# Modulation products in two of the solver's levels, decay columns ahead of the values' transposes

## The diff under test

The eight modulation products leave the end of the head. Four stand in level four of the solver, behind that level's piece of the projections, and four in level five; the sums in bank 0 are started by the first four and ended by the last four. At the beginning of a head the decay columns are transposed ahead of the wait for the previous head's result and of the values' transposes. The load of `x` behind the last modulation load gets a wait for the last `z` projection.

```diff
             load_mod2(HEADS - 1)
+            sp.wait_ge(sem("z_done"), HEADS)
             for t in range(TT):
                 sp.dma_start(x[:, t, :], A["x"][0, t * P:(t + 1) * P, :]).then_inc(sem("x_then_place_8_in"), 16)
...
-                pe.wait_ge(sem("head_done"), h + 1)
-                to_tokens(h, 2, 5)
+                def modulation(half):
+
+                    if half == 0:
+                        pe.wait_ge(sem("raw_ready"), h * 3 + 5)
+                        pe.wait_ge(sem("mod2_w_then_place_13_in"), h * 16 + 16)
+                    for g in range(4):
+                        k = half * 4 + g
+                        last = mm(bank[0][g * 32:g * 32 + 32, :], silu_cb[:, k, :], mod2_w[:, k, :], start=half == 0, stop=half == 1)
+                        if half == 1:
+                            last.then_inc(sem("mod2_done"), 1)
+
                 in_turn(pe, "head_q_ready", h)
                 for d in range(2):
                     for t in range(TT):
                         last = pe.transpose(bank[6 + d][:, tiles[t]], head_q[:, 1, 2 * t + d:2 * t + d + 1].to_broadcast([P, P]), ident[:])
                     last.then_inc(sem("gc_row_done"), 1)
+                pe.wait_ge(sem("head_done"), h + 1)
+                to_tokens(h, 2, 5)
                 fill(0, 0, KD)
...
                         fill(2, lv - 3, lv - 2)
+                    if lv in (4, 5):
+                        modulation(lv - 4)
                     pe.wait_ge(sem("N_ready"), h * 6 + lv)
                     pe.wait_ge(sem("Y_ready"), h * 6 + lv)
...
                     latent_q(3)
-                pe.wait_ge(sem("raw_ready"), h * 3 + 5)
-                pe.wait_ge(sem("mod2_w_then_place_13_in"), h * 16 + 16)
-                for k in range(KD):
-                    g = k % 4
-                    last = mm(bank[0][g * 32:g * 32 + 32, :], silu_cb[:, k, :], mod2_w[:, k, :], start=k < 4, stop=k >= 4)
-                    if k >= 4:
-                        last.then_inc(sem("mod2_done"), 1)
                 if not more:
```

## What the kernel has to compute

```python
mod = jax.nn.silu(c) @ w_mod[l] + b_mod[l]
sh1, sc1, gt1, sh2, sc2, gt2 = jnp.split(mod[:, None, :], N_MOD, axis=-1)
h = rms_norm(x, g_mix[l]) * (1.0 + sc1) + sh1
proj = h @ w_in[l]                       # q, k, v, z of 8 heads, latents, gates
...
# per head, forwards and backwards, in chunks of 64:
gc = jnp.cumsum(g.reshape(b, h, nc, CHUNK), axis=-1)
decay = jnp.where(tril, jnp.exp(jnp.where(tril, diff, 0.0)), 0.0)
lower = jnp.where(strict, jnp.einsum('bhnik,bhnjk->bhnij', k_beta, kc) * decay, 0.0)
t_inv = lax.linalg.triangular_solve(eye + lower, ...)
u = t_inv @ v_beta
w = t_inv @ (k_beta * jnp.exp(gc)[..., None])
def step(state, xs):
    v_new = u_i - w_i @ state
    o_i = qd_i @ state + intra_i @ v_new
    state = state * jnp.exp(gl_i)[..., None, None] + jnp.swapaxes(ks_i, -1, -2) @ v_new
    return state, o_i
...
x = x + gt1 * (merged @ w_out[l])
h = rms_norm(x, g_ffn[l]) * (1.0 + sc2) + sh2
x = x + gt2 * expert_choice_ffn(...)
```

## The kernel as it stood

| | before |
|---|---|
| median of 3 runs | 2677.28 us (2676.2 to 2678.05) |
| the profiled execution's own time | 2677.34 us |
| its span in the profile | 2675.4 us |
| TensorE busy | 2610.0 us (98%) |
| VectorE, ScalarE, GpSimd busy | 1026.1, 850.0, 806.7 us |
| share of TensorE in the chain that ended last | 86% |
| mean granted clock of TensorE | 0.996 of full speed |

### Profiler output for the unedited kernel

The page is one execution under the profiler, slowest core; times in us unless marked ns, Lnnn a source line. Parts: engine busy times, 40 slices in busy tenths (PEclk is TensorE's granted clock), DMA queues, the critical chain, the costliest instruction groups (busy, mean ns, idle before and its releaser), DMA issues.

```text
span 2675.4 us, 35978 instructions
## 1 busy us (share of the span) xinstructions
PE 2610.0 (98%) x14664; PEld 1999.3 (75%) x14664; DVE 1026.1 (38%) x1880; ACT 850.0 (32%) x1483; POOL 806.7 (30%) x643
## 2 busy tenths in 40 slices
PE   7999999999999999999998899999999999999998
PEld 4888888885568885444543897988888987988887
DVE  4676677524322152221222796300011785200012
ACT  3544444423332241000001437322223246322222
POOL 2232333300124320000000442344455433344453
PEclk9999999999999999999999999999999999999999
DMA  7122211311114248999999221332222321232221
GB/s 245 40 76 95 79 63 39 110 61 46 52 37 130 91 167 372 426 426 427 426 426 408 95 80 33 95 95 95 95 95 81 103 70 50 86 102 95 95 95 47
DMA packets 189624, 384.53 MB, mean 144 GB/s; under 512 B 11953, under 2 KB 146997, under 8 KB 163893
## 3 DMA queue, kind: packets, MB, share of 16 engines
q1 hardware_dynamic: 188288, 381.69, 38.4%
q10 hardware_dynamic: 1205, 0.99, 0.1%
HBM read 380.55 MB, written 2.10 MB: 143 GB/s over the span
## 4 chain that ended last, share of the span: by engine, by line
PE 86%; DVE 5%; ACT 3%; DVEq 2%; DMA 1%; issue 1%; SPq 1%; ACTq 0%; POOL 0%
PE bank L1765 14%; PE bank L1770 14%; PE bank L1769 14%; PE bank L2055 12%; PE bank L2002 2%; PE bank L1560 2%; PE bank L1631 1%; PE bank L1622 1%; PE bank L1526 1%; PE bank L1524 1%; PE bank L1525 1%; PE bank L1819 1%; DVE conf L3030 1%; PE bank L1541 1%; PE bank L1836 1%
## 5 line engine op out<-in xcount | busy, mean ns | idle before, releaser
L767 POOL TENSOR_TENSOR w_lo<-ring,w_hi 128x512 fp32r<-128x512 f32 x384 | 522.6, 1393 | 666.8 <-ACT w_hi L817 666.8
L817 ACT ACTIVATE w_hi<-ring 128x2048 fp32r<-128x2048 f32 x96 | 184.0, 1917 | 619.5 <-PE bank L1765 619.5
L1765 PE MATMUL bank<-hT_hi,w_hi 128*128 128x512 f32 (+1 forms) x944 | 356.7, 378 | 8.3 <-DVE hT_lo L2960 6.2
L1770 PE MATMUL bank<-hT_hi,w_lo 128*128 128x512 f32 (+1 forms) x944 | 351.6, 372 | 0.0
L1769 PE MATMUL bank<-hT_lo,w_hi 128*128 128x512 f32 (+1 forms) x944 | 351.3, 372 | 0.0
L1765 PEld LDWEIGHTS bank<-hT_hi,w_hi 128*128 128x128 f32 x944 | 179.0, 190 | 39.9 <-issue 6.1
L1770 PEld LDWEIGHTS bank<-hT_hi,w_lo 128*128 128x128 f32 x944 | 178.8, 189 | 31.0
L1769 PEld LDWEIGHTS bank<-hT_lo,w_hi 128*128 128x128 f32 x944 | 179.0, 190 | 30.1 <-issue 1.0
L3171 DVE TENSOR_TENSOR ffn_hT<-ffn_sg,bank 128x512 f32<-128x512 f32 x44 | 30.2, 687 | 414.8 <-PE bank L1770 414.8
L738 POOL TENSOR_TENSOR solve_S<-l_neg,level_mask 128x512 f32<-128x512 f32 x56 | 80.4, 1442 | 360.3 <-DVE l_neg L2572 343.8
L767 POOL TENSOR_TENSOR w_lo_m<-ring,w_hi_m 128x512 fp32r<-128x512 f32 x64 | 82.4, 1319 | 302.1 <-ACT w_hi_m L817 302.1
(11 more groups left out here) (551 smaller groups left out, 5346.6 us busy)
## 6 DMA issues: line engine op xcount, KB each, us to landing
ring<-in_w_gate SPq DMA_DIRECT2D x56, 1024.0 KB, 7.5
ring<-in_w_down SPq DMA_DIRECT2D x52, 1024.0 KB, 7.0
ring<-in_w_up SPq DMA_DIRECT2D x46, 1024.0 KB, 8.7
place<-in_w_up SPq DMA_DIRECT2D x40, 1024.0 KB, 18.2
place<-in_w_down SPq DMA_DIRECT2D x34, 1024.0 KB, 25.0
ring<-in_w_in SPq DMA_DIRECT2D x33, 1024.0 KB, 5.2
place<-in_w_gate SPq DMA_DIRECT2D x30, 1024.0 KB, 23.9
head_w<-in_w_in SPq DMA_DIRECT2D x32, 512.0 KB, 7.4
```

Source lines behind the costliest of these rows:

```text
L767: last = pool.tensor_tensor(w_lo[m % 2][:, cs], src[:, cs], w_hi[m % 2][:, cs].bitcast(F32), ALU.subtract)
L817: return act.activation(dst, src, ACT.Copy)
L1765: first = mm(dst, a[0], b[0], start=start, stop=False)
L1770: return mm(dst, a[1], b[0], start=False, stop=stop)
```

## On the chip

The kernel needs nearly the same time, 0.32% more.

| | before | after |
|---|---|---|
| median of 6 runs each | 2677.11 us (2675.91 to 2678.05) | 2685.74 us (2683.37 to 2687.31) |
| ratio | | 1.0032, 95% interval 1.0022 to 1.0042 |
| the profiled execution's own time | 2677.34 us | 2683.37 us |
| its span | 2675.4 us | 2681.3 us |
| mean granted clock of TensorE | 0.996 | 0.997 |

A forecast was written before the change was run, and what follows sets the result against it. The prediction took TensorE to bound the heads. Sixteen levels paying 0.75 us (12.0 us), against 6.6 us won between and behind heads, gave net +5.4 us, about 2682.8 us, range 2679.3 to 2686.0.

The forecast's parts named there:

- the heads' ends: Between heads and behind the last: removing the modulation there wins 6 x 0.5 + 1.7 + 1.9 = 6.6 us.
- The cap on the passages: Between heads: the next projection waits for VectorE's low weight parts, so six of seven gaps shrink only about 0.5 us each.
- The other side: Between heads: if low parts come early enough, all seven passages win 1.7 us; 12.0 - 13.8, about 2675.5 us.
- The price of a level: Solver levels four and five: half the modulation takes 0.93 us, so each grows about 0.75 us; 16 x 0.75 = 12.0 us.
- The idle time: First product group behind a level's wait: 1.15 us against its twin's 0.89, so only 0.26 us are idle.
- The decay columns in front: At a head's beginning: earlier decay columns only let ScalarE and VectorE reach their next wait for TensorE sooner.

## Afterwards

### Why the prediction was right, and which term it made too small

The prediction was 2682.8 us, within 2679.3 to 2686.0, more likely slower than not; the kernel took 2685.74 us against 2677.11. Direction and mechanism were right, and the time lies close to the upper end of the range because one term was too small. (By its own terms the sum is 2677.28 + 5.4 = 2682.7.)

**The main cause.** The change moves TensorE's modulation products from a place where their removal frees little into a place where they cost, net, their full length. Without the products in the levels the changed kernel took 2670.84 us, so they cost 14.9 us there (15.0 us by the trace of the heads). Yet that kernel's heads are only 5.9 us shorter than those of the kernel before (485.81 against 491.75 us from the first solver to the gate products): that is all that the heads' ends give back, where the prediction expected 6.6 us. 14.97 - 5.94 = 9.03 us is the loss in the heads. The larger part of it is a wait that takes the place of the removed products: the weights of the projections are multiplied as a high and a low part, VectorE makes the low ones, and with TensorE's wait for them out of the way the heads were 7.6 us shorter (493.17 against 500.78 us).

**The cap on the passages: right.** The prediction said that behind the output's transposes the next projection cannot begin before VectorE has made the low parts of its weights, that this gap shrinks by about 0.5 us in six of seven passages, and that only the passage into the last head wins 1.7 us. Measured were 0.42 us on average in six (15.63 us became 15.19 in the fourth) and 1.76 us in the seventh, with a wait of 1.0 us for the low parts in each of the six. The low parts themselves end 3.1 us behind the start of the output's transposes in both kernels (320.61 behind 317.52, 326.51 behind 323.41). The run that takes this wait away without taking away work, by ordering the projection's products so that those with high weight parts come first, shows that it is a cause and not only a neighbour: 2678.80 us, 6.9 us less than the changed kernel. The same reordering in the kernel before changed nothing (2677.56 us).

**The other side, as the prediction named it.** It said that with early low parts all passages would win 1.7 us. With the wait out of the way a passage does win that (15.63 to 13.95 us). The time would then be about 2675.5 us, it said; measured was 2678.80 us, for the levels cost more than it assumed.

**The price of a level: too small.** This is the mis-sized term. The prediction charged about 0.75 us a level: 0.93 us for half the modulation, less 0.26 us of idle time that it would fill, plus some 0.08 us for a longer group behind it. A level pays 0.945 us ((47.47 - 45.58) / 2). The idle time was right. The first product group behind a level's wait takes 1.15 us in the chain; its twin takes 0.89 us, and so does a group of the same shape behind the same kind of projection piece where there is nothing to wait for. The weight loads of the first group waited for ScalarE's copy in all 48 levels before, and in 32 after: the sixteen that got products wait no more. What was too small is the block itself. Four products take 1.0 us where eight take 1.85, and the group behind them takes 1.09 us, 0.20 us longer than an undisturbed one. The modulation's own successors in the kernel before show this too: 0.59 instead of 0.44 us for four transposes, 7.11 instead of 6.91 us for a piece of latent projections. 1.0 + 0.20 - 0.26 = 0.94 us. This division into three terms is read from the chains of waits; the run without the products shows only their sum. With 0.945 instead of 0.75 the prediction's sum comes to 16 x 0.945 - 6.6 = 8.5 us, against 8.6 measured; the heads' ends gave back less than the 6.6 us in it, so the agreement is in part luck.

**A wait that the list gives too short.** With the high parts first, the four transposes ahead of the projection are recorded from 321.55 us for 0.65 us, to 322.20, yet the projection starts at 321.96. A wait counted from such a recorded end comes out too short: the list of waits gave 1.02 us for the low parts, and the passages became 1.24 us shorter without it. The wait of a level's first group, likewise, does not stand in the list of TensorE's products at all, only in that of its weight loads. The Trainium skill, "Perfetto Trace Analysis", section "Per-instruction lifecycle", in its part on Tensor Engine instructions, says that the profiler estimates the end of a matmul instead of observing it. The traces agree so far, by the 0.24 us between that recorded end and the earlier start; no run here shows a true end.

**The decay columns in front: right that they give nothing.** The prediction said that they let ScalarE and VectorE reach their next wait sooner and no more. Alone, in the kernel before, they changed nothing (2677.18 us). With the modulation gone from the head's end they take 0.97 us of waiting for the previous head's result off TensorE, but in six passages the wait for the low parts returns that time: with the old order put back the passage is 15.19 us, the same. Only the last passage keeps it (17.17 us with the old order, 16.30 with the new).

**Halving the block is not the loss.** With all eight products in level five the kernel took 2685.32 us; the heads were 0.9 us shorter than with the halves. One block saves 0.15 us of its own length and the 0.20 us of one slower group behind it, but the level left without a block has its wait of 0.26 us back: 0.09 us a head, as measured (47.47 to 47.38 us).

What stays open: why a product group runs 0.20 us longer behind the modulation, and why four products take more than half of eight, was not tried. Nor was the new wait in front of the load of `x` tried alone, though the heads account for the whole loss (9.0 us of 8.6). No placement was looked for that would hide the products.

### What to carry to other kernels

Before work is taken off the end of a stage, look for the latest of all the waits at the start of the next one: removing 2 us of TensorE's work in front of a projection whose weights were ready 0.5 us ahead of it freed 0.4 us, and removing a second wait in front of that one freed nothing. And before work is put into a gap, charge it with the length that it has in that place and with what it does to the group behind it, and set only that against the gap: here each gap of 0.26 us was real and was filled, but halving the block (0.07 us) and the slower group behind it (0.20 us) cost as much.

### What was not expected of the hardware

Four modulation products on column groups take 1.0 us in TensorE's chain and eight take 1.85; a group of full-width float32 products behind either takes 1.09 us, against 0.89 us behind its own kind or behind a projection piece, and 1.15 us with the level's wait in front of it.
